# Small TensorE products placed among dense ones in the mixer of a hybrid decoder step

## The chip, the core and the metric

The kernel runs on one core of a Trainium2 chip. The metric is the device time of one execution in microseconds (us), of which the median of several runs is given. The profile is one execution recorded by the hardware profiler; its times count from the start of its span. Engines are TensorE (PE; its weight loads are PEld), VectorE (DVE), ScalarE (ACT), GpSimd (POOL) and SyncE (SP), the last of which issues most transfers.

## The reference

One layer for 320 tokens (256 of a prompt, 8 x 8 of samples with carried states), all in float32:

```
h = rms(x); p = h @ w_in                  # q, k, v, z, gates g, ga, gb, ...
o_a = gated delta rule(conv(q, k, v))     # chunks: needs inverse(I + lower)
o_b = gated linear attention(q, k, v)     # chunks and a carried state
o_a, o_b = rms per head(o) * w * silu(gate)
x = x + (sigmoid(ga) * (o_a @ w_up_a) + sigmoid(gb) * (o_b @ w_up_b)) @ w_o
x = x + moe(rms(x))                       # top 4 of 32 experts
```

The inverse is built by doubling: from blocks of 1 to blocks of 64 in levels b = 2, 4, ..., 64, each with small products X, Y and Z per tile of tokens and head. The root of the output norm of o_b (onr) is one row per head; to multiply o_b by it, a product of a row of ones with that row spreads it over 128 partitions (names nb12 to nb15). In the same way four rows of decay and four of beta are spread by one-hot products (gB0 to gB3, bB0 to bB3). k2 are the products of the samples' k and q with the carried states, v0 the new values of the first tile, rt0 the transposed values, ga0 and gb0 the first sixteenths of the two merge gates.

## The kernel before, in words

Every engine has one instruction stream written out by hand. TensorE's stream sets the order of the mixer; each product that needs a place takes the next of 8 PSUM banks in the order of `psum_order` (line 74), by `take` (line 625), which waits until the use 8 places earlier was freed by the engine that read it. `full` and `freed` (lines 365 to 374) are such waits on the other engines. Input weights come through five ring slots (`panel_in`), reloaded by SP when the last product on a panel is done; the rest of the ring holds the mixer's scratch, and from the mixer's end on it is a ring of eight 2 MB pieces of expert weights, reloaded as TensorE frees them.

TensorE's order around the change is this. First x is transposed and scaled (line 663), with a transpose of small rows (line 657) between the first and second tile; `fm` (line 648) then makes a block of 128 features for all 320 tokens from 8 products, for qkv and later for each gate. `vb` (line 714) makes the values of branch b; for the 64 sample tokens (vb2) it runs `halves` (line 710), 8 pairs of products that use one half of the array's columns each. Then the wait for the sample states and the eight spreads (lines 859 to 867) follow, then the first output gate (`out_gate`, line 869). Later come the levels of the inverse (lines 933 to 953), each from b = 8 on closed by one ones product nb (lines 955 to 961); then rt0, ga0, v0, the four k2, gb0 (lines 1012 to 1024), the output and state of the first tile, ga1, ks1, rt2, gb1 and so on.

ScalarE copies vb2 out with `take_vb` (line 1456) ahead of its exponentials of gB (lines 1488 to 1492), copies the X products of the inverse (line 1540), waits until VectorE has freed nb15 and then copies rt0 into `R`, because `R` and the roots `gsq` lie in the same place (lines 1545 to 1547). VectorE multiplies by bB (line 1871), subtracts Y and Z of each level (lines 1937 to 1943), multiplies o_b by each nb at the end of a level (line 1948) and sums the k2 (`pick`, line 1863).

Of the kernel before, what the change touches and what calls it, by code (L numbers as in the profile page):

```python
# [73 lines left out]
def psum_order():  # L74

    o = ["xT00", "xT01", "cols", "xT10", "xT11", "xT20", "xT21", "qkv0", "cst"]
    o += [f"qkv{t}" for t in range(1, QT)]
    o += ["ab", "nrm0", "nrm1", "qb0", "abt", "lr", "qb1"] + [f"nb{t}" for t in range(4)] + ["gk0", "gk1", "kb0", "kb1"]
    o += [f"nb{t}" for t in range(4, 8)] + ["z0", "z1", "z2"]
    fill = [["gc", "gbr", "bbr", "z3"], ["vb0"] + [f"tail{g}" for g in range(3)], ["vb1"], ["vb2"]]  # L80
    for lv in range(4):
        o += [f"L{lv}{s}{r}" for s in range(3 if lv == 0 else 2) for r in range(2)] + fill[lv]
    for h in range(HEADS):
        o += [f"gB{h}", f"bB{h}"]
    o += ["g0"] + [f"gT{s}" for s in range(3)] + ["ob00", "ob01", "gs0", "oi0", "oi1"] + [f"kT{s}" for s in range(3)]
    o += ["g1", "ob10", "ob11", "gs1", "ob20", "ob21", "g2"] + [f"A{s}" for s in range(3)] + ["nrm3"]
    o += ["g3"] + [f"t2{s}" for s in range(3)] + [f"Q{s}" for s in range(3)]
    for b in LEVELS[1:]:
        for s in range(3):
            if b in levels_of(s):  # L90
                o += [f"X{s}{b}"]
        for s in range(3):
            if b in levels_of(s):
                o += ([f"Y{s}{b}"] if b != levels_of(s)[-1] else []) + [f"Z{s}{b}"]
        if b >= 8:
            o += [f"nb{9 + LEVELS.index(b)}"]
    o += ["rt0", "ga0", "v0"] + [f"k2{h}" for h in range(HEADS)]
    upd = [[f"ss{h}0", f"ss{h}1", f"gss{h}0", f"gss{h}1"] for h in range(HEADS)]
    o += ["gb0", "o0", "s0", "ga1", "ks1", "rt2", "gb1", "rt1", "v2", "ga2", "v1"] + upd[0] + ["gb2", "o1", "s1", "o2", "ga3"]
    o += upd[1] + ["nrm2", "gb3"] + [f"nb{t}" for t in range(8, 12)]  # L100
    for m in range(KD):
        if m >= HEADS:
            o += [f"ga{m}", f"gb{m}"]
        o += [f"ub{m}"] + (upd[2] if m == 0 else []) + [f"ua{m}"]
        if m == 1:
            o += upd[3]
    o += [nm for nm, _ in ROUTING]
    return o
# [15 lines left out]
def build(nc, x_prompt, x_sample, state_gdn, state_gdn_conv, state_gla, norm1_w, w_in, conv_w, a_log, dt_bias,  # L124
# [3 lines left out]
    with ExitStack() as ctx:  # L128
# [75 lines left out]
        merged_s = flat(h2b, 2 * D, (KD, 64))  # L204
        gate_b23 = flat(h2b, KD * TOK, (2, TOK))
        zgb = sb("zgb", [128, 8 * TOK])
        zg = flat(zgb, 0, (8, TOK))
# [414 lines left out]
        def _(pe):  # L622
# [28 lines left out]

            pe.wait_ge(consts, 2)
            for s in range(3):
                if s == 1:
# [52 lines left out]
            def halves(o, lhs, w, start, stop, width=512):  # L707
# [4 lines left out]
                return mm  # L712

            def vb(s):
                n = TILE_N[s]
# [3 lines left out]
                for k in range(KD if s == 2 else 0):  # L719
                    mm = halves(o, hT[:, k, PROMPT:TOK], [panel(P_VB + f, KD)[:, k, :] for f in range(2)], k == 0,  # L720
                                k == KD - 1, 256)
                for f in range(2 if s < 2 else 0):
                    for k in range(KD):
# [120 lines left out]
            def gla_states():  # L844
# [4 lines left out]
                for hp in range(2):  # L849
                    for th in range(2):  # L850
                        c = 32 * (2 * hp + th)
                        for r in range(2):
# [3 lines left out]
                            if hp + th == 2:  # L856
                                done(mm, f"oi{r}")

            pe.wait_ge(s_state, 32)
            pe.wait_ge(consts, 4)  # L860
            freed(pe, "gbr")
            freed(pe, "bbr")
            for h in range(HEADS):
                for nm, r in (("gB", 0), ("bB", 32)):
                    o = take(f"{nm}{h}")
                    done(pe.matmul(o[:, 0:TOK], sel[r:r + HEADS, h, :], gb_rows[r:r + HEADS], start=True, stop=True),
                         f"{nm}{h}")

# [51 lines left out]
            for s in range(3):  # L920
# [3 lines left out]
                done(corners(o, TT[:, s], unit, (0, 64) if s < 2 else (0,)), f"t2{s}")  # L924
            products("Q")
            lts = 0
            for b in LEVELS[1:]:
                tiles = [s for s in range(3) if b in levels_of(s)]
                for s in tiles:
# [6 lines left out]
                    else:  # L936
                        for h in range(HEADS):
                            mm = pe.matmul(o[64:128, h, :], ATx[0:64, s, h, :], T_[0:64, s, h, :], start=True, stop=True)
                    done(mm, f"X{s}{b}")
                for s in tiles:  # L940
                    if b > 2:
# [12 lines left out]

                if b >= 8:
                    h = LEVELS.index(b) - 3
                    if h == 0:
                        pe.wait_ge(onr_ready, 1)
                    o = take(f"nb{12 + h}")
                    done(pe.matmul(o[:, 0:TOK], ones[32 * h:32 * h + 1, :], gsq[32 * h:32 * h + 1, 0, :], start=True, stop=True),  # L960
                         f"nb{12 + h}")

            def gate(nm, m):

                f, i = m // 4, (m % 4) // 2
                q = P_M + 2 * i if f == 0 else P_M + 6 + 4 * i
                if nm == "gb":
                    q += 1
                panel_in(q)
                done(fm(f"{nm}{m}", q, 128 * (m % 2), hT), f"{nm}{m}")  # L970

# [39 lines left out]

            rhs_rows(0, qkv[:, 8:12, :], 0)
            gate("ga", 0)
            new_values(0)
            Sg4 = Sg[:, :, :].rearrange("p (b h) e -> p b h e", h=HEADS)
            for h in range(HEADS):
                o = take(f"k2{h}")
                for z in range(2):
                    for th in range(2):
                        c = 32 * (2 * z + th)  # L1020
                        mm = pe.matmul(o[c:c + 32, :], kbqg[:, z, h, PROMPT + 32 * th:PROMPT + 32 * th + 32],
                                       Sg4[:, 4 * th:4 * th + 4, h, :], start=True, stop=True)
                done(mm, f"k2{h}")
            gate("gb", 0)
            gdn_out(0)
            new_state(0)
            gate("ga", 1)
            freed(pe, "s0")
            o = p3(take("ks1"), HEADS, 128)
# [342 lines left out]
        def _(act):  # L1372
# [112 lines left out]
            level_exp(4)  # L1485
            take_vb(2)
            for h in range(HEADS):
                o = full(act, f"gB{h}")
                for s in range(3):
# [32 lines left out]
            for h in range(HEADS):  # L1522
                step(A(gsq[:, h, :], oB[:, h, :], ACT.Square), osq_ready)
            roots(3, gsq[:, 0, :], DV, onr_ready)

# [18 lines left out]

            freed(act, "nb15")
            evac("rt0", R[:, 0, :, :], 128)
            sigmoid_gate("ga", 0)
            evac("v0", R[:, 0, :, :], 128)
# [160 lines left out]
        def _(dve):  # L1709
# [212 lines left out]
            for i, b in enumerate(LEVELS):  # L1922
                for s in range(3):
# [17 lines left out]
                    else:  # L1941
                        step(TTo(TTf[0:64, s, :, 0:64], TT[0:64, s, :, :], o[0:64, :, :], ALU.subtract))
                        free(TTo(TTf[64:128, s, :, 64:128], TT[64:128, s, :, :], o[64:128, :, :], ALU.subtract), f"Z{s}32")
                if b in (8, 16, 32, 64):

                    h = (8, 16, 32, 64).index(b)
                    o = full(dve, f"nb{12 + h}")
                    free(TTo(oB[:, h, :], oB[:, h, :], o[:, 0:TOK], ALU.mult), f"nb{12 + h}")
            for h in range(HEADS):
                pick(f"k2{h}", h % 2, Xg[:, h, :], xg2_ready)  # L1950
            o = p3(full(dve, "ks1"), HEADS, 128)
            free(TTo(v1_rows[:, :, :], qkv[:, 8:12, 128:256], o[:, :, :], ALU.subtract), "ks1")
# [265 lines left out]
```

## Time and profile before

| | |
|---|---|
| median of 3 runs | 1314.44 us (1312.93 to 1315.72) |
| profiled execution | 1312.92 us, span 1311.2 us |
| TensorE | 1263.6 us busy, 96%, 6582 matmul instructions |
| VectorE, ScalarE, GpSimd | 32%, 18%, 3% busy |
| chain that ended last | PE 78%, DMA 18% |
| HBM read | 442.30 MB, 341 GB/s over the span |

Busy time of TensorE includes the time in which matmuls stand in its pipeline, so 96% isn't 96% of its peak. One product in float32 is recorded as two matmul instructions, each with its weight load. A row of the timeline gives the start, the length from the first start to the last end, the engine, the line, what is written from what, the shapes and the count, and in brackets the idle time before it with what ended that. PEclk is the granted share of TensorE's full clock: 1.00 is 2.4 GHz and 0.50 is 1.2 GHz.

### The profile page before, as it was taken

What the parts mean: (1) busy time and instruction counts of PE and PEld (TensorE: products, weight loads), DVE (VectorE), ACT (ScalarE), POOL (GpSimd) and SP (SyncE); (2) the same over time, 40 slices, a digit from 0 to 9 for tenths busy, and PEclk for the clock granted to TensorE, in tenths of its full rate; (3) what the DMA queues carried; (4) which work ended last, traced back from release to release, by engine and by line L of the source; (5) the groups of instructions that cost most, each with busy time, mean ns of one, the idle gap of its engine ahead of it and who ended that gap; (6) DMA issues with size and microseconds to landing.
All of it is one profiled execution on the core that took longest, in us unless ns stands there. A gap on an engine that the chain in (4) does not pass through costs nothing.

```text
span 1311.2 us, 16791 instructions
## 1 busy us (share of the span) xinstructions
PE 1263.6 (96%) x6582; PEld 610.8 (47%) x6582; DVE 425.0 (32%) x816; ACT 239.7 (18%) x466; POOL 35.5 (3%) x84
## 2 busy tenths in 40 slices
PE   7999999999999999999999999999999999999996
PEld 6767686667553443443434334343443424343332
DVE  3546673650253132122322222232122223212123
ACT  3464442300220110101111010110101101010102
POOL 6000000010000000000000000000000000000000
PEclk9999998999999999999999999999999999999999
DMA  9632311347869999999999999999999999999995
GB/s 270 201 96 70 97 35 38 100 141 300 326 238 423 422 410 428 426 429 426 429 429 427 430 427 430 427 429 430 427 430 427 429 429 427 430 428 428 428 426 220
DMA packets 62331, 447.97 MB, mean 342 GB/s; under 512 B 7685, under 2 KB 30297, under 8 KB 37452
## 3 DMA queue, kind: packets, MB, share of 16 engines
q1 hardware_dynamic: 60268, 440.34, 81.8%
q0 software_dynamic: 2016, 6.99, 1.8%
q8 instruction: 31, 0.51, 0.2%
q14 instruction: 16, 0.13, 0.0%
HBM read 442.30 MB, written 5.02 MB: 341 GB/s over the span
## 4 chain that ended last, share of the span: by engine, by line
PE 78%; DMA 18%; DVE 1%; ACT 1%; issue 1%; SPq 0%; ACTq 0%; DVEq 0%
PE bank L710 40%; PE bank L648 16%; DMA ring<-in_w_gate_up_dram 15%; PE bank L1234 5%; PE bank L1159 3%; DMA ring<-in_w_down_dram 3%; PE bank L1091 2%; PE bank L1259 2%; PE bank L917 1%; PE bank L724 1%; PE bank L1151 1%; ACT zgb L1640 1%; PE bank L663 1%; PE bank L1227 0%; PE bank L881 0%
## 5 line engine op out<-in xcount | busy, mean ns | idle before, releaser
L710 PE MATMUL bank<-ring,zgb 128*64 128x512 f32 x2560 | 579.4, 597 | 9.4 <-DMA ring<-in_w_gate_up_dram 7.9
L710 PEld LDWEIGHTS bank<-ring,zgb 128*64 128x64 f32 x2560 | 174.8, 137 | 348.5 <-issue 324.3
L648 PE MATMUL bank<-hTb,ring 128*128 128x320 f32 x640 | 181.3, 442 | 1.3 <-DVE hTb L1727 0.8
L648 PEld LDWEIGHTS bank<-hTb,ring 128*128 128x128 f32 x640 | 122.3, 193 | 56.3 <-issue 9.7
L2121 DVE TENSOR_TENSOR xbuf<-xbuf,bank 128x512 f32<-128x512 f32 x83 | 57.1, 688 | 280.1 <-PE bank L1234 218.5
L710 PE MATMUL bank<-ring,oABb 128*64 128x512 f32 x512 | 114.9, 596 | 6.5 <-DMA ring<-in_w_down_dram 6.5
L1640 ACT COPY zgb<-bank 128x512 f32<-128x512 f32 x32 | 18.7, 585 | 550.8 <-PE bank L710 550.8
L2151 DVE COPY zgb<-bank 128x512 f32<-128x512 f32 x32 | 22.1, 692 | 273.5 <-PE bank L710 273.5
L1159 PEld LDWEIGHTS bank<-oABb,h2b 128*128 128x128 f32 x480 | 59.8, 196 | 34.2 <-issue 34.1
L710 PEld LDWEIGHTS bank<-ring,oABb 128*64 128x64 f32 x512 | 35.1, 137 | 73.2 <-issue 60.7
L1159 PE MATMUL bank<-oABb,h2b 128*128 128x128 f32 x480 | 68.0, 291 | 0.0
L1234 PE MATMUL bank<-hTb 128*128 128x512 f32 x136 | 67.2, 618 | 0.0
L2158 DVE TENSOR_TENSOR qkgb<-bank,masks 128x512 f32<-128x512 f32 x64 | 44.3, 692 | 35.8 <-PE bank L1259 31.6
L1653 ACT COPY hTb<-bank 64x512 f32<-64x512 f32 x62 | 35.9, 579 | 85.4 <-PE bank L710 83.4
L1259 PE MATMUL bank<-ident,zgb 128*128 128x128 f32 x256 | 37.8, 290 | 12.9 <-ACT zgb L1640 12.9
L1259 PEld LDWEIGHTS bank<-ident,zgb 128*128 128x128 f32 x256 | 33.3, 209 | 28.7 <-ACT zgb L1640 28.7
L1234 PEld LDWEIGHTS bank<-hTb 128*128 128x128 f32 x136 | 23.1, 189 | 43.5 <-issue 43.5
L648 PE MATMUL bank<-oABb,ring 128*128 128x320 f32 x128 | 35.9, 435 | 0.1
L1644 ACT ACTIVATE qkgb<-qkgb 128x512 f32<-128x512 f32 x32 | 20.2, 630 | 65.2 <-DVE qkgb L2160 65.2
L648 PEld LDWEIGHTS bank<-oABb,ring 128*128 128x128 f32 x128 | 24.1, 190 | 11.9 <-issue 1.2
L1091 PE MATMUL bank<-ring,h2b 128*128 128x512 f32 x64 | 28.8, 598 | 0.0
L2094 DVE TENSOR_TENSOR qkgb<-iota,vTM 128x192 f32<-128x192 f32 x32 | 11.5, 358 | 50.6 <-ACT hTb L1680 48.4
(414 smaller groups left out, 824.8 us busy)
## 6 DMA issues: line engine op xcount, KB each, us to landing
ring<-in_w_gate_up_dram SPq DMA_DIRECT2D x128, 2048.0 KB, 26.9
ring<-in_w_down_dram SPq DMA_DIRECT2D x62, 2048.0 KB, 29.2
ring<-in_w_in_dram SPq DMA_DIRECT2D x22, 1024.0 KB, 5.7
ring<-in_w_o_dram SPq DMA_DIRECT2D x4, 1024.0 KB, 14.0
ring<-in_w_down_dram SPq DMA_DIRECT2D x4, 1024.0 KB, 19.1
ring<-in_w_up_b_dram SPq DMA_DIRECT2D x2, 1024.0 KB, 5.0
ring<-in_w_up_a_dram SPq DMA_DIRECT2D x2, 1024.0 KB, 5.0
out_dram<-ring POOLq DMA_DIRECT2D x1, 2048.0 KB, 11.3
```

The costliest lines, as they stand in the source:

```text
L648: mm = pe.matmul(o[0:m, 0:TOK], w[:, k, c0:c0 + m], rhs[:, k, :], start=(k == 0), stop=(k == kk - 1))
L710: mm = pe.matmul(o[64 * f:64 * f + 64, 0:width], lhs, w[f] if isinstance(w, list) else w[:, width * f:width * f + width], start=start, sto ...
L1091: mm = pe.matmul(o[:, :], merged[:, s, k, :], wo_slot(k // 2)[:, c:c + 512], start=(k == 0), stop=(k == KD - 1))
L1159: mm = pe.matmul(o[:, k, :], h2[:, s, 512 * f + c:512 * f + c + 255:2], Psel[:, s, :], start=False, stop=(s == TILE_ORDER[-1]), skip_group ...
L1234: mm = pe.matmul(bank[b][:, :], GTs[:, TILE_0[s]:TILE_0[s] + 128], y_sl[:, 512 * f:512 * f + 512], start=start, stop=True)
L1259: mm = pe.transpose(bank[FMB[q]][:, 128 * j:128 * j + 128], pre[:, q, j:512:4], ident[:, :])
L1640: link(nc.scalar.copy(pre[:, 0, :], bank[PRE[0]][:, :]), pre_done[0], n * 2 + (x + 1))
L1644: link(A(sbuf_[:, :, :, :], gbuf[:, :, :, :], ACT.Sigmoid, scale=ALPHA), sg_ready, n * 2 + (x + 1))
L1653: ins = nc.scalar.copy(y_sl[SLOTS * x:SLOTS * x + SLOTS, 512 * f:512 * f + 512], bank[DN[x]][64 * f:64 * f + 64, :])
L2121: link(TTo(v, v, bank[b][:, :], ALU.add), acc_done, n * 5 + i)
L2151: link(V.tensor_copy(pre[:, 1, :], bank[PRE[1]][:, :]), pre_done[1], n * 2 + (x + 1))
L2158: inner(TTo(dst[:, :, :, :], src, bias, ALU.add))
```

## The change

Four things move and one is added. Ten products of `ones` with itself run on TensorE into bank 7 before the wait for x. The eight spreads are taken apart: seven stand behind the first seven of vb2's eight pairs of products, the eighth behind vb2; on ScalarE the copy of vb2 moves behind the exponentials of gB1. In the inverse, ga0 now stands between the X and the Z products of level 64 and the four ones products leave the levels: two follow gb0 and two follow ga1; their roots get a place of their own (`out_roots`), VectorE's multiplications by them follow the k2 sums, and ScalarE's wait for nb15 goes. v0 moves behind the k2 products. The order of the banks follows.

```diff
@@ psum_order
+        o += ["ga0"] if b == 64 else []
...
-        if b >= 8:
-            o += [f"nb{9 + LEVELS.index(b)}"]
-    o += ["rt0", "ga0", "v0"] + [f"k2{h}" for h in range(HEADS)]
+    o += ["rt0"] + [f"k2{h}" for h in range(HEADS)] + ["v0"]
...
-    o += ["gb0", "o0", "s0", "ga1", "ks1", "rt2", "gb1", "rt1", "v2", "ga2", "v1"] + upd[0] + ["gb2", "o1", "s1", "o2", "ga3"]
+    o += ["gb0", "nb12", "nb13", "o0", "s0", "ga1", "nb14", "nb15", "ks1", "rt2", "gb1", "rt1", "v2", "ga2", "v1"] + upd[0] + ["gb2", "o1", "s1", "o2", "ga3"]
@@ buffers
+        out_roots = flat(ring, W1 + 5632, (TOK,))
@@ TensorE
             pe.wait_ge(consts, 2)
+            for _ in range(10):
+                pe.matmul(bank[7][:, 0:128], ones[:, :], ones[:, :], start=True, stop=True)
...
+            def spread_rows(i):
+
+                h, (nm, r) = i // 2, (("gB", 0), ("bB", 32))[i % 2]
+                if i == 0:
+                    pe.wait_ge(consts, 4)
+                    freed(pe, "gbr")
+                    freed(pe, "bbr")
+                o = take(f"{nm}{h}")
+                done(pe.matmul(o[:, 0:TOK], sel[r:r + HEADS, h, :], gb_rows[r:r + HEADS], start=True, stop=True), f"{nm}{h}")
+
             def vb(s):
...
                     mm = halves(o, hT[:, k, PROMPT:TOK], [panel(P_VB + f, KD)[:, k, :] for f in range(2)], k == 0,
                                 k == KD - 1, 256)
+                    if k < KD - 1:
+                        spread_rows(k)
...
+            spread_rows(2 * HEADS - 1)
             pe.wait_ge(s_state, 32)
-            pe.wait_ge(consts, 4)
-            freed(pe, "gbr")
-            freed(pe, "bbr")
-            for h in range(HEADS):
-                for nm, r in (("gB", 0), ("bB", 32)):
...
+                if b == 64:
+                    gate("ga", 0)
                 for s in tiles:
...
-                if b >= 8:
-                    h = LEVELS.index(b) - 3
...
+            def spread_out_root(h):
+
+                o = take(f"nb{12 + h}")
+                done(pe.matmul(o[:, 0:TOK], ones[32 * h:32 * h + 1, :], out_roots[32 * h:32 * h + 1, :], start=True,
+                               stop=True), f"nb{12 + h}")
...
             rhs_rows(0, qkv[:, 8:12, :], 0)
-            gate("ga", 0)
-            new_values(0)
...
+            new_values(0)
             gate("gb", 0)
+            pe.wait_ge(onr_ready, 1)
+            for h in range(2):
+                spread_out_root(h)
             gdn_out(0)
             new_state(0)
             gate("ga", 1)
+            for h in range(2, 4):
+                spread_out_root(h)
@@ ScalarE
-            take_vb(2)
             for h in range(HEADS):
+                if h == 2:
+                    take_vb(2)
...
-            roots(3, gsq[:, 0, :], DV, onr_ready)
+            roots(3, out_roots, DV, onr_ready)
...
-            freed(act, "nb15")
+            sigmoid_gate("ga", 0)
             evac("rt0", R[:, 0, :, :], 128)
-            sigmoid_gate("ga", 0)
@@ VectorE
-                if b in (8, 16, 32, 64):
...
             for h in range(HEADS):
                 pick(f"k2{h}", h % 2, Xg[:, h, :], xg2_ready)
+            for h in range(HEADS):
+                o = full(dve, f"nb{12 + h}")
+                free(TTo(oB[:, h, :], oB[:, h, :], o[:, 0:TOK], ALU.mult), f"nb{12 + h}")
```

## Rows read from the trace of the kernel before

**Rows 1.** The page's part 2, TensorE's granted clock in 40 slices, in tenths

```profile
PEclk9999998999999999999999999999999999999999
```

**Rows 2.** Windows of 2 us: span, busy of PE, PEld, DVE, ACT, POOL, PEclk, DMA

```profile
140.00:142.00 2.00, 2.00 (x5) 1.25 (x4) 1.90 (x4) 1.86 (x5) 0.00 (x0) 0.50 1.10 355
...
190.00:192.00 2.00, 2.00 (x48) 1.50 (x45) 1.86 (x5) 0.00 (x0) 0.00 (x0) 1.00 0.04 8
...
198.00:200.00 2.00, 2.00 (x7) 1.14 (x7) 0.76 (x2) 0.00 (x0) 0.00 (x0) 0.50 0.00 0
```

**Rows 3.** Timeline: vb2, the spreads, the first output gate, and a later gate

```profile
132.33 3.67 PE L710 MATMUL bank<-ring,hTb 128*64 128x256 f32 x32
...
135.19 0.82 PE L710 MATMUL bank<-ring,hTb 128*64 128x256 f32 x6
...
135.94 2.42 PE L866 MATMUL bank<-xbuf 4*128 4x320 f32 x16
135.94 1.91 PEld L866 LDWEIGHTS bank<-xbuf 4*128 4x128 f32 x16 [0.38 <-issue]
136.79 0.37 ACT L1463 COPY vTM<-bank 64x256 f32<-64x256 f32 x1
138.91 6.24 PE L648 MATMUL bank<-hTb,ring 128*128 128x320 f32 x16 [0.56 <-ACT ring L1492]
...
150.39 4.47 PE L648 MATMUL bank<-hTb,ring 128*128 128x320 f32 x16
```

**Rows 4.** Timeline of TensorE: the inverse's levels, its end, and later transposes

```profile
190.63 0.80 PE L960 MATMUL bank<-xbuf,ones 1*128 1x320 f32 x2
191.36 3.30 PE L917 MATMUL bank<-ring 64*64 64x64 f32 x80
...
197.67 1.43 PE L960 MATMUL bank<-xbuf,ones 1*128 1x320 f32 x2
199.03 1.11 PE L977 MATMUL bank<-ident,h2b 128*128 128x128 f32 x4
199.94 6.63 PE L648 MATMUL bank<-hTb,ring 128*128 128x320 f32 x16
...
227.10 0.60 PE L977 MATMUL bank<-ident,ring 128*128 128x128 f32 x4
```

**Rows 5.** Windows of the expert stage, columns as in rows 2

```profile
386.00:913.00 527.00, 519.07 (x2533) 206.90 (x2529) 140.54 (x252) 60.38 (x112) 0.00 (x0) 1.00 1.00 425
913.00:1311.00 398.00, 369.09 (x1771) 143.70 (x1767) 96.21 (x167) 48.53 (x92) 0.00 (x0) 0.99 0.97 411
```

**Rows 6.** Timeline of the start, and the DMA issues' row (KB, us to landing)

```profile
1.75 0.20 POOL L540 MEMSET ones<- 128x128 f32 x1
...
4.82 0.41 SPq L448 DMA_DIRECT2D ring<-in_w_in_dram  x1
...
6.35 3.63 PE L663 MATMUL bank<-ring,xbuf 128*128 128x128 f32 x16 [6.35 <-DVE ring L1721]
9.82 0.22 PE L657 MATMUL bank<-ident,ring 68*128 68x68 f32 x1
9.89 3.92 PE L663 MATMUL bank<-ring,xbuf 128*128 128x128 f32 x32
...
11.81 2.00 PE L663 MATMUL bank<-ring,xbuf 64*128 64x64 f32 x16
14.59 4.54 PE L648 MATMUL bank<-hTb,ring 128*128 128x320 f32 x16 [0.78 <-DVE hTb L1727]
...
ring<-in_w_in_dram SPq DMA_DIRECT2D x1, 1024.0 KB, 6.8
```

**Rows 7.** Timeline of TensorE: four ones products behind a gate

```profile
256.95 0.82 PE L700 MATMUL bank<-ring,ones 1*128 1x320 f32 x8
257.70 2.42 PE L648 MATMUL bank<-oABb,ring 128*128 128x320 f32 x8
```

**Rows 8.** VectorE: a multiplication by a spread root, and a window of 2 us

```profile
196.11 0.49 DVE L1948 TENSOR_TENSOR oABb<-oABb,bank 128x320 f32<-128x320 f32 x1
...
218.00:220.00 2.00, 2.00 (x9) 1.45 (x8) 0.00 (x0) 0.00 (x0) 0.00 (x0) 1.00 0.00 0
```

More of the change, by code:

```diff
@@ L857, in gla_states @@
                                 done(mm, f"oi{r}")
+            spread_rows(2 * HEADS - 1)
             pe.wait_ge(s_state, 32)
-            pe.wait_ge(consts, 4)
-            freed(pe, "gbr")
-            freed(pe, "bbr")
-            for h in range(HEADS):
-                for nm, r in (("gB", 0), ("bB", 32)):
-                    o = take(f"{nm}{h}")
-                    done(pe.matmul(o[:, 0:TOK], sel[r:r + HEADS, h, :], gb_rows[r:r + HEADS], start=True, stop=True),
-                         f"{nm}{h}")
             def out_gate(h):
@@ L925, in _, with gate @@
             products("Q")
+            def gate(nm, m):
+                f, i = m // 4, (m % 4) // 2
+                q = P_M + 2 * i if f == 0 else P_M + 6 + 4 * i
+                if nm == "gb":
+                    q += 1
+                panel_in(q)
+                done(fm(f"{nm}{m}", q, 128 * (m % 2), hT), f"{nm}{m}")
             lts = 0
@@ L953, in _ @@
                     done(mm, f"Z{s}{b}")
-                if b >= 8:
-                    h = LEVELS.index(b) - 3
[L957 to L970, printed above, removed]
+            def spread_out_root(h):
+                o = take(f"nb{12 + h}")
+                done(pe.matmul(o[:, 0:TOK], ones[32 * h:32 * h + 1, :], out_roots[32 * h:32 * h + 1, :], start=True,
+                               stop=True), f"nb{12 + h}")
             def rhs_rows(s, src, off):
@@ L1943, in _ @@
                         free(TTo(TTf[64:128, s, :, 64:128], TT[64:128, s, :, :], o[64:128, :, :], ALU.subtract), f"Z{s}32")
-                if b in (8, 16, 32, 64):
-                    h = (8, 16, 32, 64).index(b)
-                    o = full(dve, f"nb{12 + h}")
-                    free(TTo(oB[:, h, :], oB[:, h, :], o[:, 0:TOK], ALU.mult), f"nb{12 + h}")
             for h in range(HEADS):
                 pick(f"k2{h}", h % 2, Xg[:, h, :], xg2_ready)
+            for h in range(HEADS):
+                o = full(dve, f"nb{12 + h}")
+                free(TTo(oB[:, h, :], oB[:, h, :], o[:, 0:TOK], ALU.mult), f"nb{12 + h}")
             o = p3(full(dve, "ks1"), HEADS, 128)
```

## The prediction

> **What bounds the kernel now.** I read the page first, then the busy time by 2 us stretches, then the timelines of TensorE, ScalarE and VectorE around every place that the diff touches, and last the expert stage. The page's clock line [rows 1] is the reader's first hint: in 40 slices only one or two stand below 9. The stretches of 2 us [rows 2] open that up: the clock was 0.50 at 140 to 142 us and at 198 to 200 us, that is 1.2 GHz and not 2.4. Both falls follow a run of thin products: the eight spreads of four rows [rows 3], and the level-64 products with a ones product among them [rows 4].
>
> Up to 386 us TensorE sets the pace almost alone; its timeline has hardly a gap. From 386 us the DMA engines are full (share 1.00 to 913 us, then 0.97 [rows 5]), streaming expert weights. So I first ask whether time saved in the mixer survives. It does: the stream only becomes continuous when TensorE frees the first ring pieces, and that comes at the end of the unbroken TensorE chain. A microsecond taken from the mixer starts the whole stream a microsecond earlier. I therefore count TensorE's time in the mixer one to one.
>
> **Part 1, the ones products.** The first 16 instructions on x take from 6.35 to 9.82 us, 0.217 us each; the next 16, from 9.89 to 11.81 us, 0.120 each [rows 6]. That is TensorE at half rate after idling. The ten ones products are 20 instructions of the same shape. They can start when `ones` is written (1.75 + 0.20 us, and some 0.15 to react) and take 20 x 0.217 = 4.34 us at half rate, to 6.44 us: x is delayed by 0.1. If they lift the clock by then, the first tile takes 1.92 us in place of 3.47; the order behind it is TensorE's own. Gain 1.55 - 0.1 = **1.45 us**. The cover is panel 0 of the weights: issued at 4.82 us and landed 6.8 later, at 11.6 [rows 6]; the first weight product would move from 14.59 to 13.1, so it is not late. Bounds: a loss of 0.1 (no lift) to a gain of 1.9. I take 1.45, as the rows give both rates for the same shape.
>
> The Trainium skill (TensorE: Matmul & The Clock Gate, Part 1, What's actually happening) says that the throttled state is the default and that activity releases it; no row here shows it for products of ones.
>
> **Part 2, the spreads woven into vb2.** Now vb2's 16 products take 132.33 to 135.94 = 3.61 us, and the eight spreads after them about 2.42, 0.30 each, because a spread on rows 0 to 3 and one on rows 32 to 35 run side by side [rows 3]. Then the first output gate starts at 138.91 after waiting 0.56 for a bank, and takes 6.24 us at the low clock; the same eight products take 4.47 at 150.39. So the change can recover 0.56 + 1.77 = 2.3 us.
>
> What it adds: each spread now stands alone between products of another shape. The nearest row is the lone ones product among the inverse's: from 190.63 to the next product at 191.36, 0.73 us [rows 4], with its borders. Seven such are 5.1 us, where they cost 0.30 each before. vb2 itself is cut into eight pieces. Its last six passes start at 135.19; three pairs at 3.61 / 16 = 0.22 would let the next start at 135.85, and it came at 135.94; with a late first pass I take 0.15 per added border, seven times, 1.05 us. Bounds: 0 (0.73 holds it all) and 0.38, the idle time of the weight loads in front of the spreads [rows 3]. vb2 thus ends, on the time scale of before, at 132.33 + 5.1 + 3.61 + 1.05 = 142.1.
>
> The Trainium skill (TensorEngine Tiling (Array Packing), Key Properties) says that a change of tiling mode drains TensorE; the idle 0.38 us of the loads agrees.
>
> Then a wait that isn't there now. The last spread takes the bank that vb2 used, eight places before it, so it waits until ScalarE has copied vb2 out. That copy ended at 136.79 + 0.37 = 137.16, 1.22 after vb2's products [rows 3]; today seven spreads hide it, then nothing does. The last spread starts at 143.4, and the gate at 144.15 instead of 138.91: 5.25 later, less 1.77 for the clock. Loss **3.5 us** (2.4 and 5.1 at the border bounds). Behind the waiting spread stand the whole TensorE queue; VectorE waits with it for the last beta spread, and ScalarE holds gB2 and gB3 behind vb2's copy. They end up late by the same amount and no more, since both wait for the gate's products afterwards anyway.
>
> **Part 3, the inverse.** Three ones products leave the levels: 0.73 each, but the second tile's product then waits for VectorE's subtraction, so 0.70: 2.1 us. The fourth took 197.67 to 199.03, 1.36 at the low clock. The transposes of rt0 took 1.11 against 0.60 later on, less 0.1 for the border: 0.4. The gate ga0 took 6.63 where 4.47 is the full-clock length: 2.16 [rows 3, 4]. In its new place it stands between the level-64 products and follows at once on the denser levels, so I let it keep the full clock; its two borders cost 0.35 (as 0.15 above, and the wait on ScalarE's copy between them goes). Sum 2.1 + 1.36 + 0.4 + 2.16 - 0.35 = 5.65 gained. The four ones products come back in two pairs behind dense gates: four of that kind took 256.95 to 257.70, 0.75 [rows 7], a pair no more, with 0.2 of border 0.95: 1.9 lost. Net gain **3.75 us** (3 to 4.6).
>
> The rest is covered. k2 ahead of v0 moves 16 products without adding any; v0's copy to R has gate gb0 behind it. VectorE's four multiplications of 0.49 us now follow the four k2 sums, in a stretch where VectorE does nothing (218 to 220 us) [rows 8]. If that cover went, ks1's subtraction would be late by 1 us, and gate gb1 (4.47) still stands before its reader. The spot for out_roots overlaps nothing live; ScalarE's lost wait for nb15 is worth nothing, as TensorE doesn't wait for rt0's copy. No DMA is moved.
>
> **Sum:** -1.45 + 3.5 - 3.75 = -1.7 us. The profiled execution took 1312.92 us (span 1311.2), 1.5 below the median of the three runs, 1314.44. From the median: **1312.7 us**, 0.13% less. A measurement of this kernel can tell about 0.2% (2.6 us) from no change, so I forecast no change.
>
> **Rivals.**
> 1. *The weave is nearly free.* If weights of a spread load while vb2's products still run, eight spreads cost 0.30 each as now; the bank wait stays (vb2 ends at 138.05, copied at 139.3, gate at 139.65), so part 2 becomes +0.74 - 1.77 = -1.0 and the sum -6.2: 1308.2 us. For it: spreads of different rows do run side by side. Against: the loads' idle 0.38, the lone product's 0.73, and that vb2's pieces use all 128 rows [rows 3, 4]. Chance 0.22. The Trainium skill (TensorE: Matmul & The Clock Gate, Part 3, The mechanism) states such pulling ahead for loads aimed at another row group; no row here shows it across a change of shape.
> 2. *The clock falls inside the weave* (slower). About 0.45 us (3.61 / 8) of every 1.3 is full products, the rest thin spreads and borders. Both falls came where full products were scarce, so it turns on whether that third of the time is enough. Price if it falls halfway: four spreads at 0.63 more (1.36 against 0.73), four pieces at 0.45 more, and the gate's 1.77 again: 6.1 us, sum +4.4, 1318.8 us. For it: the fall at 140 us came after only 3 us of spreads and a wait. Against: at 190 us, among half-array products of the inverse with a ones product between them, the clock was 1.00 [rows 2, 4]. Chance 0.27.
> 3. *The ones products don't lift the clock*, so that part of the change does nothing: 1.55 back, sum -0.15, 1314.3 us. Chance 0.10.
>
> **How the numbers follow.** Forecast 0.41. Faster than 0.2%: 0.20 of rival 1, and 0.10 of the forecast, where borders cost nothing (part 2 +2.4, sum -2.8): 0.30. Slower than 0.2%: 0.25 of rival 2. The rest, 0.45, is no change. The likeliest case alone spans 1310.8 to 1315.1 (part 2 from 2.4 to 5.1, part 3 from 4.6 to 3). For 8 in 10 I reach to rival 1 with its end left out, 1308.3, and to rival 2 with its end left out, 1318.5.
>
> **What would show it.** Right: the first weight product near 13.1 us; vb2 and spreads filling some 10 us, with the weight loads idle at each change between them, and a wait of TensorE for ScalarE's copy of vb2 ahead of the last spread; clock 1.00 through the gate after it and through ga0; the gate gb0 3.6 us earlier than now (1.45 + 5.65 - 3.5). Wrong: a weave under 7 us (rival 1); a clock of 0.50 within it (rival 2); the first 16 products on x still near 3.5 us (rival 3); a gain in the mixer that the expert stage doesn't keep.

## The result and the profile after

The change makes the kernel slower: 1318.27 us (median of 9 runs, 1316.45 to 1319.21) against 1313.12 (9 runs, 1312.38 to 1316.07), ratio 1.0036 with a 95% interval of 1.0028 to 1.0044. The profiled execution of after took 1316.45 us (span 1314.7), the lowest of its nine, so its trace shows less of the loss than the whole set does: 3.5 us of span, against 4.7 by the ratio (0.0036 x 1313) and 5.2 by the medians. Its mean granted clock was 0.994, that of the other eight runs 0.991 or 0.992.

Two starts of the kernel before that don't stand among its rows are needed as marks, the second weight column and the transposes behind the first output gate (TensorE's timeline; columns: start, us, operation):

```profile
19.92 1.34 PE L648 MATMUL bank<-hTb,ring 128*128 128x320 f32 x4
144.99 0.82 PE L890 MATMUL bank<-ident,ring 128*128 128x128 f32 x6
```

TensorE's timeline of after, the start:

```profile
2.01 4.64 PE L654 MATMUL bank<-ones 128*128 128x128 f32 x20 [2.01 <-POOL ones L540]
6.44 2.62 PE L665 MATMUL bank<-ring,xbuf 128*128 128x128 f32 x16
8.90 0.23 PE L659 MATMUL bank<-ident,ring 68*128 68x68 f32 x1
8.96 3.92 PE L665 MATMUL bank<-ring,xbuf 128*128 128x128 f32 x32
13.67 6.24 PE L648 MATMUL bank<-hTb,ring 128*128 128x320 f32 x16 [0.78 <-DVE hTb L1739]
...
20.68 2.69 PE L648 MATMUL bank<-hTb,ring 128*128 128x320 f32 x9
```

The ones products do what they are for: the first 16 instructions on x take 2.62 us where they took 3.63 [rows 6], and x is through earlier. But the first weight product takes 6.24 us, not 4.54 [rows 6]: the clock has fallen again, behind TensorE's wait of 0.78 us, as the stretches of 2 us show (columns as in rows 2):

```profile
14.00:16.00 2.00, 2.00 (x6) 1.27 (x5) 0.00 (x0) 0.00 (x0) 1.69 (x5) 0.67 1.06 359
16.00:18.00 2.00, 2.00 (x5) 1.35 (x4) 0.00 (x0) 0.00 (x0) 1.53 (x5) 0.50 1.09 369
```

The second weight column starts 0.76 us later than before, in this execution. One caution: from 6 to 12 us PEclk reads 1.00 in both traces, before and after, so the low rate at the very start is read from the lengths of the instructions alone (in before 0.217 us each, later 0.120).

The weave in the same timeline: its first piece of vb2 and spread, the second piece, then everything from the sixth spread on, and what follows (the rows left out between repeat the pattern of 0.65 and 0.80 us):

```profile
133.10 0.65 PE L712 MATMUL bank<-ring,hTb 128*64 128x256 f32 x4
133.69 0.80 PE L724 MATMUL bank<-xbuf 4*128 4x320 f32 x2
134.41 0.65 PE L712 MATMUL bank<-ring,hTb 128*64 128x256 f32 x4
...
140.25 0.80 PE L724 MATMUL bank<-xbuf 4*128 4x320 f32 x2
140.98 1.12 PE L712 MATMUL bank<-ring,hTb 128*64 128x256 f32 x4
142.03 1.43 PE L724 MATMUL bank<-xbuf 4*128 4x320 f32 x2
143.39 1.12 PE L712 MATMUL bank<-ring,hTb 128*64 128x256 f32 x4
145.44 1.43 PE L724 MATMUL bank<-xbuf 4*128 4x320 f32 x2 [0.92 <-ACT vTM L1475]
146.79 6.74 PE L648 MATMUL bank<-hTb,ring 128*128 128x320 f32 x16
153.37 0.82 PE L897 MATMUL bank<-ident,ring 128*128 128x128 f32 x6
```

A piece of vb2 with its spread takes 134.41 - 133.10 = 1.31 us at the full clock. From 140.98 us the same pieces take 1.12 in place of 0.65 and the spreads 1.43 in place of 0.80, and the gate, which needs some 4.5, takes 6.74. TensorE hasn't been idle up to there; its wait of 0.92 us comes 3.5 us later. TensorE's busy time and granted clock by stretches of after show it (columns: stretch, length, busy time and instructions, clock, DMA share, GB/s):

```profile
142.00:150.00 8.00, 7.08 (x16) 0.50 0.57 176
152.00:200.00 48.00, 46.90 (x715) 1.00 0.15 46
200.00:206.00 6.00, 5.73 (x66) 1.00 0.01 3
```

The fall that lay between 198 and 204 us [rows 2, 4] is gone. The end of the inverse:

```profile
202.48 4.57 PE L648 MATMUL bank<-hTb,ring 128*128 128x320 f32 x16
...
217.61 0.81 PE L976 MATMUL bank<-ring,ones 1*128 1x320 f32 x4
218.35 1.16 PE L1005 MATMUL bank<-ring,xbuf 128*128 128x128 f32 x8
...
260.97 0.82 PE L702 MATMUL bank<-ring,ones 1*128 1x320 f32 x8
```

The gate ga0 takes 4.57 us in place of 6.63 [rows 4], and a pair of ones products 218.35 - 217.61 = 0.74. The last of these rows answers to the one at 256.95 before [rows 7]. That makes a ledger of the mixer, stretch by stretch:

| stretch, between starts | before | after | difference | forecast |
|---|---|---|---|---|
| to the second weight column | 19.92 | 20.68 | +0.76 | -1.45 |
| from there to vb2 | 112.41 | 112.42 | +0.01 | 0 |
| vb2, spreads and first gate | 12.66 | 20.27 | +7.61 | +3.5 |
| from there to the four ones products | 111.96 | 107.60 | -4.36 | -3.75 |
| sum | 256.95 | 260.97 | +4.02 | -1.7 |

The expert stage takes it over as it is, full of DMA as before [rows 5]:

```profile
390.00:913.00 523.00, 515.07 (x2511) 205.14 (x2508) 137.46 (x246) 59.77 (x111) 0.00 (x0) 1.00 1.00 424
```

### The profile page after: what moved, and what is told of

Read it like the earlier page. It is cut to its first block, busy times and chain, and to the rows that moved or that the text cites. A ratio compares the mean times of both kernels' runs of the same rounds, so it can differ in the third digit from the quotient of the medians.

```text
span 1314.7 us, 16830 instructions
## 1 busy us (share of the span) xinstructions
PE 1271.2 (97%) x6602; PEld 613.7 (47%) x6602; DVE 424.7 (32%) x816; ACT 239.7 (18%) x466; POOL 35.8 (3%) x84
## 4 chain that ended last, share of the span: by engine, by line
PE 78%; DMA 18%; DVE 2%; ACT 1%; issue 1%; POOL 0%; SPq 0%; DVEq 0%; ACTq 0%; POOLq 0%
PE bank L712 41%; PE bank L648 16%; DMA ring<-in_w_gate_up_dram 15%; PE bank L1246 5%; PE bank L1171 3%; DMA ring<-in_w_down_dram 3%; PE bank L1103 2%; PE bank L1271 2%; PE bank L738 1%; PE bank L1163 1%; PE bank L924 1%; ACT zgb L1652 1%; PE bank L724 1%; PE bank L665 0%; PE bank L1239 0%
```

## The experiments

Ratios are to the kernel before, which ran beside each kernel on the same chip (1313.6 us beside the first four, 1313.48 beside the others). Two questions: do the three parts add up, and what in the weave costs so much, its borders or the clock?

**1. All but the weave.** Edit, against after:

```
-                    if k < KD - 1:
-                        spread_rows(k)
...
-            spread_rows(2 * HEADS - 1)
             pe.wait_ge(s_state, 32)
+            for i in range(2 * HEADS):
+                spread_rows(i)
...
+            take_vb(2)
             for h in range(HEADS):
-                if h == 2:
-                    take_vb(2)
```

> The changed kernel without its weave: the eight spreads stand in one group behind vb2 as before, and ScalarE copies vb2 ahead of gB0; the ones products at the start and the reordered inverse stay. Theory A (each part has its own ledger, TensorE's microseconds in the mixer come out one to one): the weave alone carries some +7.6 us, so this kernel stands at the kernel before plus 0.8 (start) minus 4.4 (inverse), some 3.6 us less, ratio 0.9973. The gate gT's products then start within 1 us of 144.99, where they started before. Rival B (the ones products shift the falls of the clock, and the weave is dear only together with them): the fall at the weave's place comes at another time, and the gain is under 2 us. Rival C (the loss lies in the expert stage): ratio 1.002 or more with the mixer's end earlier than before.

Measured: 1308.05 us (1307.13 to 1310.10), ratio 0.9959, interval 0.9945 to 0.9972. Faster than both kernels, so the weave is the whole loss: 1318.27 - 1308.05 = 10.2 us by the medians, more than the 7.6 of the ledger. TensorE's timeline:

```profile
139.19 6.23 PE L648 MATMUL bank<-hTb,ring 128*128 128x320 f32 x16 [0.55 <-ACT ring L1503]
145.26 0.82 PE L896 MATMUL bank<-ident,ring 128*128 128x128 f32 x6
```

The old place of the fall (the gate behind the grouped spreads) is back, with its old length. Theory A holds in kind, and its 3.6 us were too few: the gain is 5.4 by the ratio. B (a gain under 2 us) and C (ratio 1.002 or more) fall.

**2. The weave alone,** on the kernel before: the lines that experiment 1 takes out, put in.

> The kernel before with the weave alone: seven spreads between vb2's pieces, the last one behind vb2, and ScalarE's copy of vb2 behind gB0 and bB1; no ones products at the start, inverse as before. Theory A (additive): +7 to +8 us, ratio 1.0055, with a granted clock of 0.50 inside the weave and the gate behind it at more than 6 us. Rival B (the fall inside the weave is owed to the ones products): clock 1.00 through the weave, the gate behind it at 4.5 us, and only +3.5 us, ratio 1.0027. Rival D (the weave is nearly free): ratio below 1.001.

Measured: 1324.71 us (1322.70 to 1325.00), ratio 1.0080, interval 1.0066 to 1.0094: +10.5 us. TensorE's timeline, vb2's first piece, the last spread, the gate and the transposes behind it:

```profile
135.31 0.65 PE L710 MATMUL bank<-ring,hTb 128*64 128x256 f32 x4
...
148.77 1.43 PE L722 MATMUL bank<-xbuf 4*128 4x320 f32 x2 [0.92 <-ACT vTM L1468]
150.13 7.20 PE L648 MATMUL bank<-hTb,ring 128*128 128x320 f32 x16
157.16 0.82 PE L895 MATMUL bank<-ident,ring 128*128 128x128 f32 x6
```

From vb2 to the transposes it is 157.16 - 135.31 = 21.85 us, against 12.66 before: +9.2. The clock falls without any ones products at the start, so it isn't they that bring the fall (B), and the weave isn't nearly free (D). Theory A's size was low: it came from an execution in which the clock came back earlier. The rest of this trace's 12.1 us of span lies ahead of vb2, which starts 2.98 us later than before: 1.29 of it in the start, the rest behind a fall near 82 us (the last section).

**3. The ones products alone,** on the kernel before:

```
             pe.wait_ge(consts, 2)
+            for _ in range(10):
+                pe.matmul(bank[7][:, 0:128], ones[:, :], ones[:, :], start=True, stop=True)
```

> The kernel before with the ten products of ones at the start alone. Theory A as forecast: the clock rises some 2 us earlier and stays, -1.45 us, ratio 0.999. Theory A as the profile of the changed kernel shows it: the clock rises early but falls again in the first weight product (6.24 us in place of 4.54), +0.8 us, ratio 1.0006. Rival B (the ones products shift the later falls): the falls at 139 and at 197 us move by over 2 us, and the time moves by over 2.6 us either way.

Measured: 1311.78 us (11 runs, 1309.42 to 1315.11), ratio 0.9985, interval 0.9974 to 0.9995: -2.0 us, between -3.4 and -0.7. TensorE's timeline:

```profile
13.23 4.54 PE L648 MATMUL bank<-hTb,ring 128*128 128x320 f32 x16 [0.78 <-DVE hTb L1729]
...
145.23 0.82 PE L892 MATMUL bank<-ident,ring 128*128 128x128 f32 x6
...
199.06 4.47 PE L648 MATMUL bank<-hTb,ring 128*128 128x320 f32 x16
...
253.92 0.82 PE L702 MATMUL bank<-ring,ones 1*128 1x320 f32 x8
```

In this execution the clock stays up behind the wait of 0.78 us, and the first weight product begins 14.59 - 13.23 = 1.36 us earlier [rows 6], as forecast. So the second fall at the start, which the profile of after shows, is not there in every execution. Of rival B, the fall at 139 us stays and the one at 197 us is not there. The same trace shows the old order of the inverse without its fall (ga0 4.47): 253.92 - 145.23 = 108.69 us from the transposes to the four ones products, where the kernel before took 111.96 with the fall. Against the 107.60 of after, that separates part 3: 3.27 us of it are the clock, and 108.69 - 107.60 = 1.09 the reordering itself. Whether the ones products keep the clock up there, or this execution merely lacks that fall, one trace can't say.

**4. The reordered inverse alone,** on the kernel before; the core of its edit, which ScalarE's and VectorE's order follow as in the change:

```
+                if b == 64:
+                    gate("ga", 0)
...
-                if b >= 8:
...
-            gate("ga", 0)
-            new_values(0)
...
+            new_values(0)
             gate("gb", 0)
+            pe.wait_ge(onr_ready, 1)
+            for h in range(2):
+                spread_out_root(h)
             gdn_out(0)
             new_state(0)
             gate("ga", 1)
+            for h in range(2, 4):
+                spread_out_root(h)
```

> The kernel before with the reordered inverse alone: the gate ga0 inside level 64, the four ones products of the output roots in two pairs behind gb0 and ga1, k2 ahead of v0. Theory A: -4.4 us, ratio 0.9967, with clock 1.00 from 143 us to the end of the mixer and ga0 at 4.5 us. If the forecast's own terms hold: -3.75 us, ratio 0.9971. Rival B (the missing fall in the inverse is owed to the other parts): the clock still falls near 197 us, and the gain is 2 us or less, ratio 0.9985.

Measured: 1309.36 us (9 runs, 1308.22 to 1311.30), ratio 0.9973, interval 0.9963 to 0.9983: -3.5 us by the ratio, -4.2 by the medians. TensorE's timeline:

```profile
145.96 0.82 PE L894 MATMUL bank<-ident,ring 128*128 128x128 f32 x6
...
195.07 4.57 PE L648 MATMUL bank<-hTb,ring 128*128 128x320 f32 x16
...
253.56 0.82 PE L700 MATMUL bank<-ring,ones 1*128 1x320 f32 x8
```

253.56 - 145.96 = 107.60 us, to the hundredth what after shows, and the clock is 1.00 there without the other parts: theory A holds, B falls. The parts add up: 0.9985 + 0.9973 + 1.0080 - 2 = 1.0038, measured 1.0036; the three intervals together leave some 0.002 either way.

**5. The weave by pairs,** against the weave alone:

```
-                    if k < KD - 1:
-                        spread_rows(k)
+                    if k in (1, 3, 5):
+                        spread_rows(k - 1)
+                        spread_rows(k)
...
+            spread_rows(2 * HEADS - 2)
             spread_rows(2 * HEADS - 1)
```

> The kernel before with the weave by pairs: the spreads of one head (gB, bB) stand side by side behind every second of vb2's pieces, the last pair behind vb2, so that half of the borders go. Theory A1 (the weave's cost is its borders, 0.73 for a lone spread and 0.15 for a cut piece, and the fall follows from them): four pairs at some 0.75 and vb2's 3.61 with three cuts at 0.15 are 7.1 us, the wait for ScalarE's copy 0.9, the gate behind it 4.5, together 12.5 where the kernel before has 12.7: within 1 us of the kernel before, clock 1.00 throughout. Theory A2 (thin products beside a wait are enough for the fall, however few borders there are): clock 0.50 before the gate ends, +2 to +5 us.

Measured: 1312.60 us (12 runs, 1311.00 to 1315.56), ratio 0.9994, interval 0.9984 to 1.0004. TensorE's timeline, the first piece and pair, the end and what follows:

```profile
132.53 1.08 PE L710 MATMUL bank<-ring,hTb 128*64 128x256 f32 x8
133.54 0.81 PE L722 MATMUL bank<-xbuf 4*128 4x320 f32 x4
...
140.52 4.57 PE L648 MATMUL bank<-hTb,ring 128*128 128x320 f32 x16
144.93 0.82 PE L897 MATMUL bank<-ident,ring 128*128 128x128 f32 x6
```

A pair takes 0.81 us, as long as a lone spread (0.80). The stretch is 144.93 - 132.53 = 12.40 us (expected 12.5), and the gate is at the full clock. Theory A1 holds; the 10.5 us of the weave are gone with half of its borders. Fewer borders and thin products set closer together come in one edit here, so which of the two keeps the clock isn't shown.

**6. The weave with dense products in it,** against the weave alone:

```
                 o = take(f"{nm}{h}")
+                for _ in range(2):
+                    pe.matmul(o[:, 384:512], ones[:, :], ones[:, :], start=True, stop=True)
```

> The kernel with the weave alone, and two products of ones (128 rows by 128 columns each) ahead of each spread, in its own bank's unused columns: 16 products more, which nobody reads. They cost some 0.24 us each at the full clock, 3.9 us together, or more with borders. Theory A (of the weave's price some 6 us are the clock that falls for want of dense products): the clock stays at 1.00 through the weave and the gate takes 4.5 us, so that in spite of the added work the kernel is as fast as the weave alone or up to 2 us faster, ratio to the kernel before 1.006 to 1.008. Rival E (the clock falls for the changes of shape or the gaps, not for want of dense products): the fall stays, and the time is the weave's plus 4 to 6 us, ratio 1.011 to 1.013.

Measured: 1324.78 us (6 runs, 1318.12 to 1325.94), ratio 1.0069, interval 1.0046 to 1.0092. TensorE's timeline, the first piece, the last spread and the gate:

```profile
135.32 0.65 PE L710 MATMUL bank<-ring,hTb 128*64 128x256 f32 x4
135.91 0.71 PE L723 MATMUL bank<-ones 128*128 128x128 f32 x4
136.55 0.80 PE L724 MATMUL bank<-xbuf 4*128 4x320 f32 x2
...
151.22 0.80 PE L724 MATMUL bank<-xbuf 4*128 4x320 f32 x2
151.95 6.27 PE L648 MATMUL bank<-hTb,ring 128*128 128x320 f32 x16
```

Each two ones products cost 136.55 - 135.91 = 0.64 us, 5.1 for all, and there are more changes of shape than in the weave; yet all eight spreads run at 0.80, the full clock, up to 151.95 us. That speaks against rival E inside the weave. Only in the gate, which follows the wait of 0.92 us for ScalarE's copy, the last two ones products and the last spread, the clock falls, and the gate takes 6.27. In two of the six runs (1318.12 and 1319.26) the mean granted clock was 0.998, in the other four, with the profiled one, 0.993; so with 5.1 us of added work these two still beat every run of the weave alone. They have no trace. The trace of experiment 9, with one short fall, near 82 us, has 0.997, so at 0.998 the falls in the gate and in the old inverse can hardly be there. An estimate without them comes out near: 1313.5 + 3.1 (the weave at the full clock, worked out below) + 5.1 - 3.3 (the inverse, by experiment 3) = 1318.4. Theory A holds for the weave and missed the gate.

**7. Three more ones products in the wait at the start,** against experiment 1:

```
+            for _ in range(3):
+                pe.matmul(bank[7][:, 0:128], ones[:, :], ones[:, :], start=True, stop=True)
             for s in range(3):
                 for f in range(2):
                     freed(pe, f"xT{s}{f}")
```

> The changed kernel without its weave, and three more products of ones in TensorE's 0.78 us wait ahead of the first weight product. Theory F (in some executions the clock falls a second time there, 6.2 us in place of 4.5 for the first weight product, because the wait is empty): the fall goes, the first weight product takes 4.5 us in every execution, and the kernel is up to 1.7 us faster than without them. Rival: what counts lies ahead of the wait, and the fall stays; or the fall is rare, and the time is within 0.5 us.

Measured: 1307.75 us (6 runs, 1305.84 to 1308.13), ratio 0.9951, interval 0.9937 to 0.9966; 0.3 us below experiment 1, within the uncertainty. In the profile the first weight product took 4.55 us. The traces with the wait left empty show the fall there in four of nine, those with ones products in it in none of three (this and experiments 9 and 10): it points to theory F, and too few executions were seen to settle it. Three of the four falls are in the four traces that have the ten ones products and an empty wait, one is in the five without them, so the ones products may themselves make this fall likelier; that too stays open. The gate behind the grouped spreads took 7.59 us in this profile, 6.23 in experiment 1's.

**8. Four ones products among the grouped spreads,** against experiment 1:

```
                 o = take(f"{nm}{h}")
+                for _ in range(4 if i == 6 else 0):
+                    pe.matmul(o[:, 384:512], ones[:, :], ones[:, :], start=True, stop=True)
```

> The changed kernel without its weave, and four products of ones ahead of the last pair of the grouped spreads, in a spread's own bank. They cost 4 x 0.24 = 1.0 us and a border or two, of which the wait of 0.55 us for a bank ahead of the gate takes in a part. Theory A (the clock falls there for want of dense products): the fall at 139 us goes, the gate takes 4.5 us in place of 6.2, and the kernel is some 1 us faster than without them. Rival E (the gaps and borders decide): the fall stays, and the kernel is 0.5 to 1.5 us slower.

Measured: 1309.76 us (7 runs, 1306.19 to 1310.64), ratio 0.9961, interval 0.9945 to 0.9977: 1.7 us above experiment 1 by the medians, not told apart by the ratios. TensorE's timeline:

```profile
138.24 1.16 PE L725 MATMUL bank<-ones 128*128 128x128 f32 x8
...
140.41 7.57 PE L648 MATMUL bank<-hTb,ring 128*128 128x320 f32 x16
```

The fall stays, as rival E had it. That the gate takes 7.57 us isn't owed to the ones products, as it took 7.59 in experiment 7 without them. Theory A failed here: a microsecond of dense products behind six spreads doesn't keep the clock.

**9. Two groups of four,** against experiment 7: the groups, and ScalarE's copy of vb2 behind gB0.

```
+                    if k == 3:
+                        for i in range(HEADS):
+                            spread_rows(i)
...
-            for i in range(2 * HEADS):
+            for i in range(HEADS, 2 * HEADS):
                 spread_rows(i)
...
-            take_vb(2)
             for h in range(HEADS):
+                if h == 1:
+                    take_vb(2)
```

> All parts of the change but the weave's form: ones products at the start (and three in the wait behind them), the reordered inverse, and the spreads in two groups of four, one behind vb2's fourth piece and one behind its last. Theory A (thin work in small groups among vb2's pieces costs two borders, and the clock holds): vb2 3.61, one cut 0.15, two groups of four at some 1.3, a wait of 0.2 and the gate at 4.5 are 11.1 us, 1.5 less than the 12.7 of the grouped spreads with their fall; ratio to the kernel before 0.994. If four spreads in a row are enough for the fall: the gate at 6.2 us, and no gain over the grouped form, ratio 0.995 to 0.996.

Measured: 1306.46 us (5 runs, 1305.09 to 1307.58), ratio 0.9943, interval 0.9930 to 0.9957: the lowest median of all (experiment 7's interval overlaps). TensorE's timeline of the stretch, whole:

```profile
132.70 1.95 PE L714 MATMUL bank<-ring,hTb 128*64 128x256 f32 x16
134.58 1.34 PE L726 MATMUL bank<-xbuf 4*128 4x320 f32 x8
135.86 1.95 PE L714 MATMUL bank<-ring,hTb 128*64 128x256 f32 x16
137.73 1.79 PE L726 MATMUL bank<-xbuf 4*128 4x320 f32 x8
139.46 4.57 PE L648 MATMUL bank<-hTb,ring 128*128 128x320 f32 x16
143.87 0.82 PE L901 MATMUL bank<-ident,ring 128*128 128x128 f32 x6
```

143.87 - 132.70 = 11.17 us (expected 11.1), 1.5 less than before, at the full clock.

**10. Four pairs in the same kernel,** against experiment 7 (ScalarE's copy of vb2 stands behind gB1):

```
+                    if k in (1, 3, 5):
+                        spread_rows(k - 1)
+                        spread_rows(k)
...
-            for i in range(2 * HEADS):
-                spread_rows(i)
+            spread_rows(2 * HEADS - 2)
+            spread_rows(2 * HEADS - 1)
```

> As the kernel with two groups of four, but with the spreads in four pairs, behind every second of vb2's pieces. Theory A: as in the kernel before with pairs alone, 12.4 us from vb2's start to the end of the gate, clock 1.00 throughout; 0.3 less than the grouped form with its fall, ratio to the kernel before 0.995, which is 1.2 us slower than the groups of four if these keep the clock.

Measured: 1308.42 us (5 runs, 1308.18 to 1308.97), ratio 0.9961, interval 0.9947 to 0.9975. The stretch took 12.41 us in the profile, at the full clock. The groups of four were expected to be 1.2 us faster; the medians differ by 2.0. By the medians the pairs are no faster than the grouped spreads of experiment 7 (1307.75), though the stretch took 14.01 us there (145.29 - 131.28); of the two traces only the pairs' has a fall near 82 us (the last section), which takes that back.

## Why the prediction was wrong

**The bound** was read rightly: a microsecond of TensorE's mixer is a microsecond of the kernel. The ledger's +4.02 comes back in the span as +3.5, the expert stage shows nothing new, and in all eleven traces the span's difference to before lies within 1 us of the mixer's.

**Part 1** was sized about rightly (-1.45; alone -2.0, between -3.4 and -0.7). The first weight product starts at 13.18 to 13.67 us in the four traces with the ten ones products and an empty wait, and at 14.59 to 15.91 in the five without them; the profile of before, from which the forecast was made, is the earliest of the five. What part 1 left out is the empty wait of 0.78 us behind x: in the profile of after the clock, once up, fell there again, and the gain became a loss of 0.76. The step on the cover asked only whether panel 0 would land in time, not what the clock does in the wait. The rule of the Trainium skill that the prediction cited (TensorE: Matmul & The Clock Gate, Part 1, What's actually happening: throttled by default, released by activity) agrees with the lengths in after: 20 instructions of ones products at 0.22 us each, then 2.62 us for the first 16 on x in place of 3.63. From start to the next start they took 8.90 - 6.44 = 2.46 us, where the forecast had 1.92; in experiment 3 they took 1.89 (6.57 to 8.46).

**Part 2 is the step that failed.** Its borders were right: 0.73 for a spread and 0.60 for a piece with its border are 1.33, and 1.31 was measured; the wait for ScalarE's copy of vb2 came where the forecast put it, 0.92 us in place of 1.3. At the full clock the stretch would be 8 x 1.31 + 0.92 + 4.4 = 15.8 us, +3.1 against 12.66, near the forecast's +3.5. But the forecast took 1.77 off "for the clock", as if woven spreads could not bring a fall, though it had itself read both falls of before as coming behind thin products, and the weave takes none of these away. They did bring one, in both profiles of the weave. The rest of its price is the clock: 20.27 - 15.8 = 4.5 us in after, 21.85 - 15.8 = 6.0 in the weave alone. That was rival 2, slower, with a chance of 0.27, a price of 6.1 and a sum of +4.4 (measured +4.7). That its 1318.8 us lies so near the 1318.27 is in part luck: it counts from 1314.44, the median of three runs, where the nine runs of before have 1313.12. The reason against rival 2 was a neighbour that is not alike: the inverse at 190 us also runs products on a part of the array (64*64) with a ones product among them at the clock 1.00 [rows 2, 4], but there one ones product stands among 80 or more instructions of a level, while in the weave a spread follows every piece of four instructions, with a border on either side. Which of these differences counts, no run here tests.

Rival 1 (nearly free weave) is refuted by 1.31 us for a piece and spread: a lone spread (0.80) is no cheaper than a pair (0.81). Rival 3 is refuted by the first products on x.

**Part 3** was right in mechanism and low by 0.6: -4.36 against -3.75. Of the forecast, 2.16 (ga0), 0.4 (transposes) and 1.36 - 0.73 = 0.63 (the fourth ones product) were the clock's, 3.19 in all; experiment 3 gives 3.27. The reordering itself was forecast at 3.75 - 3.19 = 0.56 and gave 1.09; 0.42 of that difference are the two pairs of ones products, 0.74 each and not 0.95. It needs the clock to stay up through the new order: so it did in all seven traces that have it, while the old order shows its fall in four of five (all but experiment 3's).

**The sum** then is -2.0 + 10.5 - 3.5 = +5.0 us by the ratios of the three parts alone, and 4.7 was measured. Against the forecast's -1.7, part 2 alone is off by 7.0 (10.5 against 3.5), the others by 0.6 and less.

What stays open: what exactly lets the clock fall. Pairs (two traces) and groups of four (one) keep it, lone spreads (two) and a group of eight (six, with experiment 8's) don't; ones products between pieces keep it through the weave, but ones products behind six spreads don't. The wait ahead of the gate isn't needed for it: in experiment 8 nothing is idle there and the clock falls, and in the weave it falls ahead of the wait. Nor is a wait enough: the last group of four in experiment 9 holds one of some 0.45 us (1.79 against 1.34) and keeps the clock. What sets these apart, and why one execution shows a fall and another doesn't, no run here tells.

## What to carry to other kernels

Small products of another shape are cheapest side by side: here a pair on different rows took what a single one did (0.81 and 0.80 us), and each lone one put between dense products pays two borders. Where they must be spread, try groups of a few, and look at the granted clock of that very stretch: here a cut piece of vb2 took 0.14 us more than in a row (0.59 against 0.45), a lone spread 0.43 more than in the group (0.73 against 0.30), and a fall of the clock cost 1.7 to 6.0. Where an edit is priced "less so much for the clock", ask what the clock does in the new order, and let that be the first row to look for.

## What was not expected of the hardware

Falls are not the same in each execution of the same instructions. In four of eleven traces of kernels other than before (experiments 2, 3, 9 and 10) the clock also fell for a few microseconds near 82 us, where the instructions are those of before; experiment 9's stretch (columns as above):

```profile
80.00:88.00 8.00, 8.00 (x25) 0.79 0.38 129
```

TensorE is busy throughout there, so the clock can fall with no idle time that the trace shows. Thin products stand just ahead here too: in experiment 9 four ones products and two products of 16 rows, from 78.66 to 80.79 us. In the trace of before the same ones (79.99 to 82.12 us) bring no fall. It makes each profile of this kernel a sample: the same weave cost 7.6 us in one trace, 9.2 in another, and 10.2 (after against experiment 1) by the medians. And dense products that follow at once on a thin stretch can come too late, as experiment 8 shows.
